# Split blocks in pairs behind six light blocks, in a hybrid decoder layer on eight cores

**Profiler page.** How to read it: one execution, slowest core, us unless ns; L and a number is a source line. 1 busy time by engine, 2 the same in 40 slices (tenths; PEclk the granted TensorE clock), 3 DMA queues, 4 the chain that set the end, 5 groups by cost and what they waited for, 6 DMA issues and landing times.

```text
span 1000.0 us, 13625 instructions; the slowest of 8 cores (997.3 to 1000.0 us)
## 1 busy us (share of the span) xinstructions
PE 849.8 (85%) x5638; PEld 443.4 (44%) x5638; DVE 294.7 (29%) x594; ACT 241.6 (24%) x378; POOL 284.2 (28%) x440
## 2 busy tenths in 40 slices
PE   8799999999999999999989756766777676758785
PEld 6567666666666666666653211221222122212121
DVE  4651545454544164545444140000000000000012
ACT  4233444344424243445331011000000000000000
POOL 2236252625352425252502011222222222300001
PEclk9999999999999999999999988899888999888798
DMA  8999999999999999999999999999999999999998
GB/s 269 338 339 336 329 341 335 340 337 335 340 333 332 339 342 334 334 343 340 330 319 342 340 336 347 336 347 340 345 344 342 343 343 339 345 345 335 341 338 300
DMA packets 35389, 335.84 MB, mean 336 GB/s; under 512 B 4032, under 2 KB 5120, under 8 KB 6400
## 3 DMA queue, kind: packets, MB, share of 16 engines
q1 hardware_dynamic: 35040, 333.92, 98.3%
q10 hardware_dynamic: 288, 1.06, 0.3%
HBM read 329.90 MB, written 5.06 MB: 335 GB/s over the span
## 4 chain that ended last, share of the span: by engine, by line
PE 59%; DMA 36%; DVE 3%; SPq 1%; issue 1%; ACT 0%; ACTq 0%; DVEq 0%
PE acc L742 30%; DMA w_more<-in_weights 20%; DMA w_raw<-in_weights 16%; PE grp L753 8%; PE grp L754 7%; PE grp L755 7%; PE turned L774 2%; PE ssd L861 1%; PE ssd L831 1%; PE ssd L851 1%; DVE x L1144 1%; PE ssd L798 0%; SPq L646 0%; DVE w_low L1058 0%; DVE dt_steps L1088 0%
## 5 line engine op out<-in xcount | busy, mean ns | idle before, releaser
L753 PE MATMUL grp<-x_pack,w_high 128*128 128x258 f32 x640 | 186.4, 291 | 2.1 <-DVE w_low L1058 2.1
L754 PE MATMUL grp<-x_pack,w_high 128*128 128x258 f32 x640 | 182.5, 285 | 0.0
L755 PE MATMUL grp<-x_pack,w_low 128*128 128x258 f32 x640 | 180.5, 282 | 0.0
L1379 POOL TENSOR_TENSOR w_low<-w_raw,w_high 128x384 fp32r<-128x384 f32 x81 | 108.7, 1351 | 231.8 <-ACT w_high L909 231.8
L742 PE MATMUL acc<-w_raw,x_back 128*50 128x512 f32 x704 | 164.3, 601 | 0.0
L742 PE MATMUL acc<-w_raw,x 128*36 128x512 f32 (+1 forms) x480 | 121.6, 655 | 47.3 <-DMA w_raw<-in_weights 42.8
L753 PEld LDWEIGHTS grp<-x_pack,w_high 128*128 128x128 f32 x640 | 120.7, 189 | 30.2 <-issue 24.8
L755 PEld LDWEIGHTS grp<-x_pack,w_low 128*128 128x128 f32 x640 | 122.6, 192 | 0.0
L754 PEld LDWEIGHTS grp<-x_pack,w_high 128*128 128x128 f32 x640 | 121.7, 190 | 0.0
L909 ACT ACTIVATE w_high<-w_raw 128x1024 fp32r<-128x1024 f32 x81 | 85.4, 1066 | 133.0 <-PE grp L755 68.4
L1058 DVE TENSOR_TENSOR w_low<-w_raw,w_high 128x640 fp32r<-128x640 f32 x81 | 75.1, 937 | 91.4 <-ACT w_high L909 90.6
(11 more groups left out here) (214 smaller groups left out, 782.8 us busy)
## 6 DMA issues: line engine op xcount, KB each, us to landing
w_raw<-in_weights SPq DMA_DIRECT2D x190, 1024.0 KB, 14.0
w_raw<-in_weights SPq DMA_DIRECT2D x15, 4096.0 KB, 27.9
w_more<-in_weights SPq DMA_DIRECT2D x10, 4096.0 KB, 27.4
w_raw<-in_weights SPq DMA_DIRECT2D x3, 2816.0 KB, 27.0
w_raw<-in_weights SPq DMA_DIRECT2D x3, 2048.0 KB, 23.3
w_more<-in_weights SPq DMA_DIRECT2D x2, 2048.0 KB, 23.0
state_s<-in_state SPq DMA_DIRECT2D x1, 2048.0 KB, 17.4
out_ssm_p<-state_p SPq DMA_DIRECT2D x1, 2048.0 KB, 30.5
```

The lines of the kernel that those rows point to most:

```text
L753: pe.matmul(out, whi[:, SPLITS[s] % HIGHS, c], x_pack[:, k, 0, :], start=first, stop=False)
L754: pe.matmul(out, whi[:, SPLITS[s] % HIGHS, c], x_pack[:, k, 1, :], start=False, stop=False)
L755: ins = pe.matmul(out, wlo[:, place_of(s), c], x_pack[:, k, 0, :], start=False, stop=last)
L1379: pool.tensor_tensor(wlo[:, place_of(s), part], raw[:, place_of(s), part], whi[:, SPLITS[s] % HIGHS, part].bitcast(F32), ALU.subtract).the ...
```

**Starting point.**

| what | value |
|---|---|
| median of 3 runs | 1001.75 us (1001.72 to 1069.29) |
| profiled execution | 1001.84 us, span 1000.0 us (the slowest core, 997.3 to 1000.0) |
| busy: TensorE, weight load, VectorE, ScalarE, GpSimd | 849.8, 443.4, 294.7, 241.6, 284.2 us |
| moved by DMA | 335.84 MB, mean 336 GB/s |
| mean granted clock of TensorE, slowest core | 0.942 |
| load of one block, issue to landing | median 14.0 us |

**Reference program.**

```python
def layer(x, s_ssm, s_conv, s_pool, s_ffn, start_pos, lw):
    proj = x @ w_in
    z, xbc, dt_raw, pool_in, gate_raw = jnp.split(proj, IN_SPLITS, axis=-1)
    xbc, new_conv = causal_dwconv(xbc, s_conv, conv_w, conv_b)
    xs, bm, cm = jnp.split(jax.nn.silu(xbc), (D_INNER, D_INNER + N_GROUPS * D_STATE), axis=-1)
    dt = jax.nn.softplus(dt_raw + dt_bias)
    y, new_ssm = ssd_scan(xs, dt, a, bm, cm, s_ssm)
    y = gated_rmsnorm(y + d_skip * xs, z, norm_w)
    y_a = y @ w_br
    y_b, new_pool = pool_mix(pool_in, s_pool, start_pos, w_pool, pool_scale)
    g_a, g_b = jnp.split(jax.nn.sigmoid(gate_raw + b_gate), 2, axis=-1)
    mix = (g_a * y_a + g_b * y_b) @ w_out
    x1 = layer_norm(ALPHA * x + mix, ln1_g, ln1_b)
    h, new_ffn = causal_dwconv(x1 @ w_up, s_ffn, fconv_w, fconv_b)
    hg, hv = jnp.split(h, 2, axis=-1)
    x2 = layer_norm(ALPHA * x1 + (jax.nn.silu(hg) * hv) @ w_down, ln2_g, ln2_b)
```

**Patch.** The order of the list BLOCKS behind the dense part. Before, each split block stands behind three light ones. After, the count of light blocks advances only with every second split block, by six. With blocks of the split slabs numbered from 0, blocks 7 and 8 stand in a row, then come six light ones, blocks 9 and 10, six light ones, and so on up to 37 and 38; block 39 stands alone at the end behind the last six. Nothing else is edited; the stages follow the list.

```diff
 _spread = len(_split) - BARE - DENSE
 _done = 0
 for _n, _b in enumerate(_split[BARE:]):
-    _upto = 2 * (_n + 1) if _n < DENSE else 2 * DENSE + (len(_light) - 2 * DENSE) * (_n + 1 - DENSE) // _spread
+    _pairs = (_n + 1 - DENSE) // 2
+    _upto = 2 * (_n + 1) if _n < DENSE else 2 * DENSE + (len(_light) - 2 * DENSE) * _pairs // (_spread // 2)
     BLOCKS.extend(_light[_done:_upto])
     BLOCKS.append(_b)
     _done = _upto
```

**Predicted.** The prediction took TensorE's own work to set the pace of the first half, just ahead of the transfers. It summed 1001.75 + 38 (eight waits) + 1 (small terms) to about 1041 us, range 1020 to 1062.

**Outcome.** New time over old: 1.0513, so slower.

The changed kernel took 1053.58 us (median of 4 runs, 1053.02 to 1054.86) beside 1002.46 us before (median of 4 runs, 1001.72 to 1069.29): 1.0513 times as long, 95% interval 1.05 to 1.0525. The profiled execution has a span of 1053.1 us. In some executions, whatever the kernel, some cores hold a lower granted clock for long stretches and take longer; the profiled executions of four of the six experiments were such, and those are read on the cores whose clock stayed up, not by their whole times.

What follows compares the result with a forecast made beforehand.

Steps and rivals of the forecast that it cites:

- the main mechanism: Where a pair straddles two split slabs, the next slab's first step waits until ScalarE evacuates all four grp banks; 38 us.
- The waits: At eight slab boundaries, ScalarE's queue behind the last step keeps TensorE standing still 4.7 us each, 38 us in all.
- The small terms: Inside pairs, late rounding costs another 0 to 6 us; fewer changes between split and light give back perhaps 3 us.
- the rounding of the third and fourth step of a pair: Inside a pair, it must wait until the first and second step free their high part; 0 to 6 us in all.
- fewer changes between split and light blocks: In the new block order, fewer such changes give back perhaps 3 us.
- TensorE against the transfers: Up to about 480 us, TensorE's own work sets the pace, just ahead of the transfers; its losses delay every later load.
- The rival: In the split phase transfers are the real limit, the ring's backlog rides over stalls; about 1003 us, chance 0.08 within 2%.

**Why the prediction was right, and where a term was missing.**

The prediction was 1041 us (1020 to 1062), slower; measured were 1053.58 us. The side and the main mechanism were right. The sum missed a term: it came to 39 us more than before, 12 us short of the measured 51.1 us.

**The main cause.** The changed order puts the last block of one split slab directly ahead of the first of the next at eight places. There TensorE must wait until ScalarE has evacuated the four banks of grp: eight new waits of 38.3 us in sum. Behind each, TensorE also worked at half the granted clock for a while, which cost about 17 us more. The split phase, which lasts until the last matmul into grp, ended at 506.4 us before and at 555.2 us after. With pairs put inside a slab, so that light blocks cover every evacuation, these waits were gone, and the one of its five executions in which every core kept its clock took 997.06 us, beside 998.02 us of the kernel before on the same chip.

**The waits: right.** The prediction added up the instructions of ScalarE behind the end of a slab, one rounding, two evacuations, decay, slab copy, two evacuations, to 4.7 us and took that eight times, 38 us. Measured were five waits of 4.07 or 4.08 us, one of 4.61 and two of 6.67 us. The common wait came out shorter since TensorE was not yet idle when ScalarE began: the rounding started at 156.71 us and the last evacuation was done at 161.46 us, 4.75 us as summed, but TensorE still had matmuls of the scan until 157.45 us. At the two long ones ScalarE is also held by table loads, one before the rounding and one between the evacuations:

```profile
271.24 1.28 ACT L1005 ACT_TABLE_LOAD   x1
272.54 0.32 ACT L1005 ACTIVATE z<-z 128x144 f32<-128x144 f32 x1
272.76 1.04 ACT L910 ACTIVATE w_high<-w_raw 128x1024 fp32r<-128x1024 f32 x1
273.71 0.36 ACT L941 ACTIVATE conv_in<-grp 128x257 f32<-128x257 f32 x1
...
275.28 1.28 ACT L965 ACT_TABLE_LOAD   x1
276.57 0.40 ACT L965 ACTIVATE decay<-ssd 128x272 f32<-128x272 f32 x1
```

The sum agrees to 1 us, but partly by luck: the common wait was sized 0.6 us too long and the table loads were left out. The loads took 1.28 us; the Trainium skill, "ScalarE: Activation LUTs", section "What ACT_TABLE_LOAD costs", gives about 1283 ns, and this trace agrees. The further 1380 ns of drain that it counts with each load do not show here: the evacuation ahead of the second load ended at 275.26 us, and the activation behind it started at 276.57 us. That ScalarE's order decides was shown as well: with the four evacuations put ahead of the rounding, the decay and the copy, the waits summed to 21.7 us.

**The missing term: the clock behind a wait.** The sum counted only the time in which TensorE stands still. In each of the eight waits the granted clock fell from 1.00 to 0.50, and TensorE then worked at 0.50 for 3.2 to 6.0 us, 34.7 us in all. The matmuls into grp then start 0.215 us apart instead of 0.12 us, so the trace gives a loss of about 15 us. The runs gave somewhat more. Filling the waits with matmuls that nothing reads kept the clock at 1.00 and ended the split phase at 538.6 instead of 555.2 us, with 38.8 us of fill and waits in place of the 38.3 us: 16.6 us. A first fill, twice as long, gave 17.0 us by its own difference. These compare single cores of different chips, whose phases end up to 5.5 us apart within one execution. The Trainium skill, "TensorE: Matmul & The Clock Gate", section "HAM oscillation — how this bites in real kernels", works out the penalty of the low clock as its duration times one minus the clock ratio. By that rule the 47.8 us that these eight stretches last would cost 23.9 us; the runs gave 16.6 and 17.0, since 13.1 us of these stretches lie in the waits themselves, where they cost nothing more.

**The small terms: one right, one too small.** The prediction allowed 0 to 6 us for the rounding of the third and fourth step of a pair; the wait of grp for low parts was 1.7 us in the changed kernel and 1.6 before, so nothing. It allowed 3 us back for fewer changes between split and light blocks; the two filled runs, whose clock never fell, give about 6.5. From the 506.4 us of before, 38.8 us of fill and waits lead to 545.2, and the phase ended at 538.6; 72.0 us of fill lead to 578.4, and it ended at 571.9. Most of it can be read from the starts of TensorE's instructions: from the last light matmul to the first split one it is 0.52 us where two light ones are 0.22 us apart, and from 60 us on there are 30 such changes before and 14 after, which makes 4.8 us. In the same places the weight loads of grp sat idle for "issue" 26 times (21.5 us) from 95 to 505 us before and 9 times (7.4 us) after. No run changed this alone.

**TensorE against the transfers.** The prediction had TensorE set the pace of the first half, up to about 480 us, just ahead of the transfers. The phase ended at 506.4 us, but the reading held: lost time came through one for one. Between the two fills 33.2 us more of fill and waits (72.0 and 38.8) ended the phase 33.3 us later (571.9 and 538.6). Saved time did not show: the pairs inside a slab make the same fewer changes between light and split, yet their phase ended at 507.7 us. The transfers, at a share of 0.99 to 1.00 there, could have allowed little more. But they are not what took the gain: in its list of waits TensorE waited for no transfer, and its idle time of 1.0, 1.8 and 1.5 us in the three windows from 200 to 500 us is, up to 0.4 us, three waits for VectorE's sums of the branch slabs, 3.9 us, that the kernel before did not have in the phase. They stand in the list of that kernel from 20 to 560 us (core 2), which has one more behind the phase:

```profile
PE acc L743 <- DVE branch_sums L1222: 3.8, 3, 1.5
...
PE acc L743 <- DVE branch_sums L1214: 1.0, 1, 1.0
```

What took the rest is open. The rival, that the backlog of the ring would ride over each stall, fell. The waits of the DMA queue for a free place, from 95 to 505 us of core 0, of the kernel before:

```profile
SPq L646 <- PE grp L755: 188.4, 32, 7.0
SPq L646 <- PE acc L742: 173.3, 96, 3.1
```

and of the changed one:

```profile
SPq L647 <- PE grp L756: 222.4, 29, 14.6
SPq L647 <- PE acc L743: 141.5, 84, 3.1
```

The longest wait grew from 7.0 to 14.6 us, beside a median of 14.0 us from issue to landing of a load before, so the transfers ran out of issued loads. The windows behind the third wait of TensorE (it ended at 218.79 us on core 6) show it (length, busy time and count of each engine, clock, DMA share, GB/s):

```profile
221.00:222.00 1.00, 1.00 (x7) 1.00 (x7) 0.93 (x4) 0.00 (x0) 0.00 (x0) 0.50 0.83 352
222.00:223.00 1.00, 1.00 (x6) 1.00 (x6) 0.93 (x3) 0.00 (x0) 0.00 (x0) 0.50 0.08 33
223.00:224.00 1.00, 1.00 (x7) 1.00 (x6) 0.96 (x4) 0.00 (x0) 0.00 (x0) 0.50 0.00 0
```

On that core nothing moved for 4.5 to 6.2 us behind five of the eight waits, 27 us in all; in the kernel before and in the one with its pairs inside a slab no such pause stands in the phase.

**What is left.** 48.8 us lie in the phase. The rest of core 0's span grew by 2.8 us (492.3 to 495.1); with 341 GB/s against 339 in 560 to 1000 us the transfers there were not slower, and the cause is not settled. It is hardly more than the spread of the cores: the rest is 492.3 to 494.1 us long before and 492.4 to 497.9 us after, with medians 1.0 us apart.

**What to carry to other kernels.**

When a list of work is regrouped, look for the places where two users of the same PSUM banks become neighbours: what stood between them was what hid the evacuation, and the wait is the whole queue of the evacuating engine, with its table loads, not the evacuation alone. Price a wait of TensorE as the wait plus what the low clock behind it costs; here TensorE worked at 0.50 for 3 to 6 us behind each wait, which cost about 2 us each, 17 us on top of 38. Where TensorE and the transfers both are nearly full, as here, a loss of TensorE counts in full, and nothing says that a gain will.

**What the hardware showed that was not expected.**

- Float32 matmuls of 512 columns that all went to one half of a bank's partitions started 0.44 us apart (18 issues in 7.93 us); light ones, which alternate between the two halves, took 0.22 us an issue (20 in 4.48 us) with as long a recorded duration of each (594 and 596 to 601 ns). The fill also used the same weights each time, and which of the two makes the pace was not isolated. The recorded duration did not tell the pace here.
- The clock fell in all of the five waits of 4.07 or 4.08 us. With the evacuations first, the waits were 2.3 to 3.5 us and it still fell at seven of eight (at six of eight on two other cores of that execution). With the waits filled but for 0.5 us, once 1.0 us, it stayed up at all eight places.
- The longer fill, which kept TensorE busy through the whole split phase, ran on six cores of its chip at a mean clock of 0.846 to 0.861 and on the other two at 0.947 and 0.951. The six were granted 0.81 for three stretches of about 160 us each between 121 and 680 us, and cores 0 and 1, 2 and 3, 4 and 5 each went into them within 1 us of each other; the other two never were. Shorter stretches at 0.81 stand in other runs too, and whether the order of the work brings them on is open.
